# Fetching weights in groups of four slots, 128 rows of 32 KB each, with a ring of 12 slots

## The edit

All weights become one tensor in HBM, in their order of use. A plan of fetches joins four neighbouring slots to one DMA, up to slot 243; behind it come fetches of two slots, and of one, one, one and one, the last again in four pieces. In a group of four each partition's 32 KB lie together in HBM and in the ring. A fetch waits until all the slots that it overwrites are done, and TensorE waits at the first slot of a group alone. The ring has 12 slots.

```diff
-RING = 14
+RING = 12
+GROUP = 4
+TAIL = (2, 1, 1, 1, 1)
...
+def fetches(n_slots):
+    sizes = [GROUP] * ((n_slots - sum(TAIL)) // GROUP) + list(TAIL)
+    assert sum(sizes) == n_slots
+    out, first, used = [], 0, [0] * RING
+    for n in sizes:
+        at = first % RING
+        assert at + n <= RING
+        used[at] += 1
+        out.append((first, n, 16 * used[at]))
+        first += n
+    return out
...
     stream, done = weight_stream()
+    groups = fetches(len(stream))
+    landing = {first: value for first, _, value in groups}
...
-            for s, (name, i) in enumerate(stream):
-                if s >= RING:
-
-                    sp.wait_ge(slot_done, s - RING + 1)
+            for s, n, _ in groups:
+                if s + n > RING:
+
+                    sp.wait_ge(slot_done, s + n - RING)
+                at = s % RING
+                rows_in = w[s * P:(s + n) * P, :].rearrange("(p q) m -> p q m", q=n)
                 if s < len(stream) - 1:
-                    sp.dma_start(ring[:, s % RING, :], w[name][i]).then_inc(landed[s % RING], 16)
+                    sp.dma_start(ring[:, at:at + n, :], rows_in).then_inc(landed[at], 16)
                 else:
                     for k in range(PIECES):
                         piece = slice(k * NW, k * NW + NW)
-                        sp.dma_start(ring[:, s % RING, piece], w[name][i][:, piece]).then_inc(piece_landed[k], 16)
+                        sp.dma_start(ring[:, at, piece], rows_in[:, 0, piece]).then_inc(piece_landed[k], 16)
...
-                pe.wait_ge(landed[s % RING], 16 * (s // RING + 1))
+                if s in landing:
+                    pe.wait_ge(landed[s % RING], landing[s])
                 return ring[:, s % RING, :]
...
-    names = list(shared)
+    stream, _ = weight_stream()
+    parts = []
+    for s, n, _ in fetches(len(stream)):
+        parts.append(np.stack([shared[name][i] for name, i in stream[s:s + n]], axis=1).reshape(n * P, SLOT))
+    shared = {"weights": np.concatenate(parts)}
```

More of the change, by code:

```diff
@@ L1059 @@
     out = nc.dram_tensor("out", (P, DC, HW), F32, kind="ExternalOutput").ap()
-    block_program(nc, {n: arg[n] for n in names}, arg["x_window"], arg["vectors"], arg["spread_rows"], arg["w_s_t"],
+    block_program(nc, arg["weights"], arg["x_window"], arg["vectors"], arg["spread_rows"], arg["w_s_t"],
                   arg["pool_matrix"], arg["key_mask"], arg["head_sinks"], arg["b_s_t"], arg["pool_map"], out)
```

## What the kernel has to compute

```python
h = rms_norm(x, norm_mix_pre[l])
z = h @ w_in[l]                      # split among the four mixers
y_a = gmlp_mixer(za, ...) @ a_w_out[l]
y_b = sliding_window_attention(q, k, v, b_sinks[l]) @ b_w_out[l]
y_c = multiscale_pool(zc, c_w_map[l], c_scale[l])
y_d = conformer_conv(zd, ..., d_w_out[l])
merged = sigmoid(h @ w_gate[l, 0] + b_gate[l, 0]) * y_a   # and so for b, c, d, summed
x = x + rms_norm(merged @ w_o[l], norm_mix_post[l])
h2 = rms_norm(x, norm_ffn_pre[l])
gu = h2 @ w_ffn_in[l]
f = (silu(gu[..., :D_FF]) * gu[..., D_FF:]) @ w_ffn_out[l]
x = x + rms_norm(f, norm_ffn_post[l])
```

## The kernel as it stood

| what | value |
|---|---|
| timed runs, median | 799.87 us |
| profiled execution, slowest core (core 3): its span | 801.7 us |
| spans of the eight cores | 796.7 to 801.7 us |
| TensorE busy / weight loads | 587.1 us (73%) / 215.1 us (27%) |
| VectorE / ScalarE / GpSimd busy | 128.7 / 88.3 / 3.2 us |
| read from HBM | 264.69 MB, mean of all traffic 331 GB/s |
| chain that ended last | DMA 77%, PE 19%, DVE 2% |

### Profiler output for the unedited kernel

How to read it: one execution, slowest core, us unless ns; L and a number is a source line. 1 busy time by engine, 2 the same in 40 slices (tenths; PEclk the granted TensorE clock), 3 DMA queues, 4 the chain that set the end, 5 groups by cost and what they waited for, 6 DMA issues and landing times.

```text
span 801.7 us, 6238 instructions; the slowest of 8 cores (796.7 to 801.7 us)
## 1 busy us (share of the span) xinstructions
PE 587.1 (73%) x2633; PEld 215.1 (27%) x2633; DVE 128.7 (16%) x295; ACT 88.3 (11%) x158; POOL 3.2 (0%) x9
## 2 busy tenths in 40 slices
PE   3999987666667666676788977777666667756666
PEld 2454431111112111111233331313222222312124
DVE  3039410400040022004621000010101000000011
ACT  2002141100010021012121000010101000000012
POOL 1000000000000000000000000000000000000000
PEclk9999999999999999999767878788999998999999
DMA  8999999999999999999999999999999999999992
GB/s 277 346 341 338 339 336 339 338 342 342 342 336 345 336 343 340 340 344 334 340 341 341 337 338 338 337 341 341 336 342 340 338 339 341 331 348 336 343 323 84
DMA packets 38185, 265.63 MB, mean 331 GB/s; under 512 B 4399, under 2 KB 4847, under 8 KB 6157
## 3 DMA queue, kind: packets, MB, share of 16 engines
q1 hardware_dynamic: 37296, 263.73, 96.8%
q10 hardware_dynamic: 861, 1.49, 0.6%
HBM read 264.69 MB, written 0.52 MB: 331 GB/s over the span
## 4 chain that ended last, share of the span: by engine, by line
DMA 77%; PE 19%; DVE 2%; SPq 1%; ACT 0%; issue 0%; DVEq 0%; ACTq 0%
DMA ring<-w_ffn_in 31%; DMA ring<-w_gate 30%; DMA ring<-w_ffn_out 11%; PE psum L714 8%; PE psum L736 7%; DMA ring<-w_o 5%; PE psum L939 2%; DMA x<-x_window 1%; SPq L283 1%; PE psum L891 1%; PE psum L749 0%; DVE stats L482 0%; DVE ht_region L636 0%; DVE x L640 0%; PE psum L723 0%
## 5 line engine op out<-in xcount | busy, mean ns | idle before, releaser
L736 PE MATMUL psum<-ring,cmap_region 128*64 128x512 f32 x704 | 185.3, 660 | 72.5 <-DMA ring<-w_ffn_in 70.3
L736 PE MATMUL psum<-ring,ht_region 128*64 128x512 f32 x576 | 138.9, 603 | 58.5 <-DMA ring<-w_gate 58.3
L939 PE MATMUL psum<-ring,mixers 128*64 128x256 f32 x704 | 96.2, 431 | 31.0 <-ACT mixers L309 18.7
L736 PEld LDWEIGHTS psum<-ring,cmap_region 128*64 128x64 f32 x704 | 49.4, 146 | 202.5 <-DMA ring<-w_ffn_in 100.0
L309 ACT ACTIVATE mixers<-psum 64x512 f32<-64x512 f32 (+3 forms) x66 | 34.6, 528 | 419.3 <-PE psum L736 346.8
L736 PEld LDWEIGHTS psum<-ring,ht_region 128*64 128x64 f32 x576 | 36.8, 136 | 157.2 <-DMA ring<-w_gate 110.1
L939 PEld LDWEIGHTS psum<-ring,mixers 128*64 128x64 f32 x704 | 55.2, 154 | 68.9 <-ACT mixers L309 20.9
L714 PE MATMUL psum<-ring,ht_region 128*128 128x512 f32 (+1 forms) x160 | 64.7, 565 | 0.8 <-DVE ht_region L515 0.8
L604 DVE TENSOR_TENSOR g_sum<-psum,g_tmp 64x512 f32<-64x512 f32 x16 | 10.9, 682 | 217.4 <-ACT g_tmp L309 217.4
L668 DVE TENSOR_TENSOR mixers<-psum,mixers 64x512 f32<-64x512 f32 x11 | 7.5, 683 | 235.5 <-ACT mixers L309 235.5
L723 PE MATMUL psum<-ring,mixers 128*64 128x512 f32 x128 | 33.8, 666 | 14.1 <-DMA ring<-w_o 7.4
(11 more groups left out here) (118 smaller groups left out, 174.8 us busy)
## 6 DMA issues: line engine op xcount, KB each, us to landing
ring<-w_ffn_in SPq DMA_DIRECT2D x88, 1024.0 KB, 33.6
ring<-w_gate SPq DMA_DIRECT2D x64, 1024.0 KB, 34.3
ring<-w_ffn_out SPq DMA_DIRECT2D x43, 1024.0 KB, 33.7
ring<-w_o SPq DMA_DIRECT2D x16, 1024.0 KB, 34.7
ring<-w_branch SPq DMA_DIRECT2D x12, 1024.0 KB, 34.6
ring<-w_d SPq DMA_DIRECT2D x8, 1024.0 KB, 21.4
ring<-w_q SPq DMA_DIRECT2D x4, 1024.0 KB, 37.7
ring<-w_av SPq DMA_DIRECT2D x4, 1024.0 KB, 33.1
```

The source lines that it names most:

```text
L736: last_mm = mm(psum[half, bank, :], lhs[:, k, OWN], slot[:, i * NW:i * NW + NW], start=k == 1 or (k == 0 and bias_row is None), stop=k >= ...
L939: last_mm = mm(psum[half, c, 0:HW], f_t[:, j % 2, i, :], slot[:, at:at + HW], start=j == 0 and i == 0, stop=j == FC - 1 and i == SLOT_KT - 1)
```

## Measured

The kernel now needs 0.91% more time.

The changed kernel takes 809.38 us (median of 10 runs, 802.48 to 817.22) where the kernel before takes 800.64 us in the same session (median of 10, 798.46 to 804.81). The ratio is 1.0091 with a 95% interval of 1.0068 to 1.0114; the quotient of the two medians, 1.0109, lies inside it. Ratios leave out the runs in which the cores of one half of the chip were slower than the others at a lower clock: two of these ten, and two of four in a later session beside the experiments. In that session the other two took 813.74 and 816.40 us (mean 815.1) against 804.99 us before, a quotient of 1.0125, for which two runs give no interval.

The account below looks back on a forecast made before the run. The prediction took the kernel to be bound by its weight stream. Five microseconds of idle stream at the norm, less what a shorter chain saves, gave 800 + 4 = 804 us, with a range of 784 to 816.

Parts of the forecast that it names:

- issuing is off the path and the rate hardly moves: Whole weight stream: same bytes in a quarter of the fetches; issuing costs nothing, and no row shows 8 KB rows limit it.
- the norm starves the stream, by 5 us: Norm between mixers and feed-forward: slots 116 to 119 become one group, next fetch restarts the stream at 423, queue empties near 418.
- at the start the twelve slots of the first fill just about cover: Kernel start: TensorE needs 36.7 us for ten slots and starts about 6 us later; the first fill just about covers this.
- The sum: Whole kernel: 800 + 4 = 804 us, five microseconds of idle stream less a shorter chain's saving; slower by over 0.2% at 0.50.

## Review

### Why the prediction was right on the side and short on the size

The main cause is idle stream. The kernel is bound by its 262 MB of weights, and the change makes it ask for them in units of four slots, in a ring that holds three such units. In two places TensorE is busy or waiting for so long that no unit comes free, and the DMA engines, which before were busy throughout, stand still. In the profiles of the changed kernel the eight cores lost on average 7.7 us around the norm in one session, and 6.3 us there and 4.1 us in the first stage in another. 10.4 us of 805 is 1.3%, and that session's two runs were 1.25% slower. With 8 KB rows and the same waits the kernel was 1.97% slower; with the same ring and long rows, but single fetches in those two places, no stream was idle there and it was 0.32% faster than before.

Point by point:

- **That issuing is off the path and the rate hardly moves.** It was said that no row shows 8 KB rows holding the stream back. One session bears this out: with the same waits, 32 KB rows ran at 339 to 343 GB/s in the late stages and 8 KB rows at 340 to 341. The first profile after had 345 to 348 there, against 339 or 340 before; that was not seen a second time, and what gave it is open. The Trainium skill, "DMA: Bandwidth & Descriptors", section "Bandwidth", lists higher rates for larger DMAs, 341 GB/s at 1 MB and 425 at 16 MB, for a single core. No such gain shows between the two kernels with the same waits and fetches of 1 and 4 MB, with all cores streaming and several fetches queued.
- **That the norm starves the stream, by 5 us.** Right in place and mechanism, too small: 4.8 to 10.8 us by core, 7.7 us on average. The times behind it were off too. The group across the norm was forecast to land at 393.5 us, to be used up at 421 and to leave the queue empty near 418. On the slowest core TensorE had worked through the group's first half by 390.4 us without a wait, so the group had landed sooner, and was through with its second half at 411.5 us; the stream stood still from about 405 us to 413, not from 418 to 423. So both times behind the forecast 5 us were ten to thirteen us late, and it was only near the measured size because they were late together. It also left out that the groups ahead can make TensorE late for the norm. With slots 116 to 131 and those of the start fetched singly, TensorE waited 4.69 us for the group before, w_o was done at 395.5 us on the slowest core, and 3.5 us of the idle stream stayed on average; with slots 96 to 131 and the start so, it was done at 383 us and nothing stayed.
- **That at the start the twelve slots of the first fill just about cover.** This step failed. TensorE's first product starts 9.3 us later (25.57 against 16.24 us), not 6. In the first profile of the changed kernel, at a granted clock of 0.92 or more between 60 and 160 us, the stream was just covered; in the second it was covered on two cores at 0.93, and on the six at 0.88 to 0.90 it stood still for 4 to 7 us (a mean clock below 1 is a mix of stretches at 2.4 and 1.2 GHz). With single fetches in the first stage it stayed full at 0.87 to 0.91 too. The sum was made at the full clock of one core, although in the kernel before two other cores ran this stage at 0.81 and lost nothing. They had single fetches, 14 slots and a first product at 16 us; 12 slots, single fetches and a first product at 16 to 17 us were enough as well. The clock does not decide alone: with groups of 8 KB rows one core at 0.93 lost 8 us there.
- **The sum.** 804 us was forecast, 809.38 measured, inside the range. Two terms were too small: the norm, and the first stage, which was booked at zero. How they make up the missing 5 us in the ten runs is not shown: the only one of them with a profile has 7.7 us of idle stream at the norm, none in the first stage, a faster stream behind it, and 802.48 us.

The lower clock of the changed kernel is no cause in itself. The kernel with single fetches in both places has the same clock, 0.863 to 0.878, and is faster than the one before. In these runs a low clock went with a loss only where fetches came in groups as well. The smaller ring alone is none either: with 12 slots fetched one by one the ratio was 1.0018 (0.9992 to 1.0044).

What stays open: whether the late release or the late landing of a group weighs more, which no run took apart; whether a larger ring would carry the groups; why the granted clock is lower with groups; and the last 0.3% that the kernel with single fetches in both places wins. Its stream reads 339 to 341 GB/s in the stages with long rows, too close to before to tell. Idle stream and time do not agree in every run either: with slots 116 to 131 alone fetched singly, 5.5 us of idle stream (0.7%) stand against 1.09% of time, and what slowed the stream on the four cores with the longest spans there, 337 GB/s against 342 on the others, is not known.

### What to carry to other kernels

The reserve of a ring is not its size but what is still queued at the worst moment, counted in units of the fetch: with groups of four in twelve slots it is two groups at best. At the norm one fetch was asked for when TensorE was halfway through the last four slots of w_o, near 387 us, and the next at 411.5 us: the pause of 16 us, with the two slots on either side of it, left some 24 us between requests, and the queue ran out after about 18. So before making fetches larger, find the stages where the consumer is slower than the stream or pauses, put their length at the lowest granted clock that any core shows against the queue, and keep small units there and for some slots ahead. A stream whose DMA engines are busy throughout gains from larger fetches only if the rate itself rises, which has to be measured with the waits held the same.

### What the runs showed that was not expected

Stream that a core leaves unused, because it has no fetch queued, goes in part to its neighbour. Between 410 and 420 us of the profile after, cores 2, 3, 4 and 5:

```profile
410.00:420.00 10.00, 10.00 (x50) 3.26 (x48) 0.68 (x1) 2.51 (x3) 0.00 (x0) 1.00 0.77 262
...
410.00:420.00 10.00, 10.00 (x48) 3.23 (x46) 2.05 (x3) 3.10 (x4) 0.00 (x0) 1.00 1.01 410
...
410.00:420.00 10.00, 10.00 (x46) 3.27 (x44) 0.68 (x1) 2.51 (x3) 0.00 (x0) 0.91 0.46 157
...
410.00:420.00 10.00, 10.00 (x48) 3.23 (x46) 0.68 (x1) 2.51 (x3) 0.00 (x0) 1.00 0.94 367
```

Core 3 moves 410 GB/s while core 2 moves 262, and core 5 moves 367 while core 4 moves 157; with both at work a core has 339 to 348. Cores of other pairs get nothing of it: in the later profile of the changed kernel, cores 0 and 1, which lost nothing in the first stage, read 331 and 334 GB/s from 110 to 120 us, while the other six had DMA shares of 0.59 to 0.82:

```profile
110.00:120.00 10.00, 10.00 (x48) 4.09 (x46) 4.18 (x9) 3.79 (x4) 0.00 (x0) 0.85 1.01 331
...
110.00:120.00 10.00, 10.00 (x46) 4.14 (x43) 4.58 (x9) 4.48 (x6) 0.00 (x0) 0.85 1.00 334
```

The Trainium skill, "HBM Reference", section "Specifications (TRN2)", says that the two cores of a pair share one memory domain and that a core alone gets more than its share, about 425 GB/s; the trace agrees, with 410 GB/s on a core whose neighbour was idle for a quarter of the time. So bandwidth that one core of a pair leaves unused is partly taken up by the other, and a core's own idle time overstates a little what the pair loses.
